# FFN down projections by Strassen's scheme (seven block products in place of eight) in a two-layer hybrid step

**Trace summary.** The page is one execution under the profiler, slowest core; times in us unless marked ns, Lnnn a source line. Parts: engine busy times, 40 slices in busy tenths (PEclk is TensorE's granted clock), DMA queues, the critical chain, the costliest instruction groups (busy, mean ns, idle before and its releaser), DMA issues. The chain is left out here.

```text
span 2462.1 us, 46461 instructions
## 1 busy us (share of the span) xinstructions
PE 2408.9 (98%) x19198; PEld 2341.7 (95%) x19198; DVE 1230.9 (50%) x1710; ACT 766.4 (31%) x1131; POOL 269.3 (11%) x194
## 2 busy tenths in 40 slices
PE   8999999998999999999999999999989999999997
PEld 8999999997799999999999999999967999999997
DVE  6434334787545434345754343457865453343456
ACT  4212223435533222223332121233465232221231
POOL 0000003101140000004300000040010400000043
PEclk9999999999999999999999999999999999999998
DMA  4322223211022222223223222232110222222231
GB/s 158 109 84 85 85 77 94 85 61 50 1 61 87 85 78 85 80 83 94 87 77 116 77 85 86 77 103 78 58 36 1 86 77 86 77 85 85 78 94 65
DMA packets 60284, 194.28 MB, mean 79 GB/s; under 512 B 9137, under 2 KB 13489, under 8 KB 60153
## 3 DMA queue, kind: packets, MB, share of 16 engines
q1 hardware_dynamic: 58864, 190.12, 25.1%
q10 hardware_dynamic: 1296, 2.38, 0.3%
HBM read 188.59 MB, written 3.88 MB: 78 GB/s over the span
## 5 line engine op out<-in xcount | busy, mean ns | idle before, releaser
L1493 PE MATMUL ps<-xg_hi,w_hi 128*128 128x288 f32 x3616 | 778.9, 297 | 12.5 <-DVE w_lo L870 11.1
L1493 PE MATMUL ps<-xg_lo,w_hi 128*128 128x288 f32 x3616 | 774.9, 296 | 0.0
L1493 PE MATMUL ps<-xg_hi,w_lo 128*128 128x288 f32 x3616 | 774.7, 296 | 0.0
L1493 PEld LDWEIGHTS ps<-xg_hi,w_hi 128*128 128x128 f32 x3616 | 583.1, 189 | 15.0 <-DVE w_lo L870 11.1
L1493 PEld LDWEIGHTS ps<-xg_lo,w_hi 128*128 128x128 f32 x3616 | 583.3, 189 | 0.0
L1493 PEld LDWEIGHTS ps<-xg_hi,w_lo 128*128 128x128 f32 x3616 | 583.0, 189 | 0.0
L870 DVE TENSOR_TENSOR w_lo<-w_raw,w_hi 128x1024 fp32r<-128x1024 f32 x344 | 427.6, 1244 | 235.4 <-ACT w_hi L576 229.8
L576 ACT ACTIVATE w_hi<-w_raw 128x1024 fp32r<-128x1024 f32 x344 | 360.4, 1049 | 388.6 <-PE ps L1493 388.0
L1493 PE MATMUL ps<-hid_hi,w_hi 128*128 128x288 f32 x1664 | 356.5, 296 | 0.0
L1493 PE MATMUL ps<-hid_lo,w_hi 128*128 128x288 f32 x1664 | 356.4, 296 | 0.0
L1493 PE MATMUL ps<-hid_hi,w_lo 128*128 128x288 f32 x1664 | 356.2, 296 | 0.0
(11 more groups left out here) (223 smaller groups left out, 1597.2 us busy)
## 6 DMA issues: line engine op xcount, KB each, us to landing
w_raw<-w_all SPq DMA_DIRECT2D x344, 512.0 KB, 3.6
h<-x_t ACTq DMA_DIRECT2D x8, 288.0 KB, 7.6
y_t<-y SPq DMA_DIRECT2D x16, 144.0 KB, 1.9
uq_w<-uq SPq DMA_DIRECT2D x2, 768.0 KB, 5.3
p_raw<-p_t SPq DMA_DIRECT2D x2, 576.0 KB, 6.5
ukv_w<-ukv SPq DMA_DIRECT2D x2, 384.0 KB
ckv<-ckv_c SPq DMA_DIRECT2D x2, 256.0 KB, 5.3
ckv_o<-ckv SPq DMA_DIRECT2D x2, 256.0 KB, 3.8
```

Of the source, the lines that this page charges most:

```text
L1493: ins = pe.matmul(ps[:, bank(u) + c, 0:HALF], w, m[:, k, c * HALF:(c + 1) * HALF], start=(k == kts[0] and i == 0), stop=(k == kts[-1] and ...
```

**Timings so far.**

- Time, median of 3: 2464.92 us
- Profiled execution, its span: 2462.1 us
- PE busy: 2408.9 us (98%), 19198 matmuls
- DVE busy: 1230.9 us (50%)
- ACT busy: 766.4 us (31%)
- POOL busy: 269.3 us (11%)
- `w_lo` splits on VectorE, x344: 427.6 us, 1244 ns each
- `w_hi` splits on ScalarE, x344: 360.4 us, 1049 ns each
- adds of a down tile into `h`, x96: 72.8 us, 758 ns each
- DMA, mean: 79 GB/s

**Task.**

```python
def swiglu(u, w_up, w_down):
    gate, val = jnp.split(u @ w_up, 2, axis=-1)
    return (jax.nn.silu(gate) * val) @ w_down

def layer_forward(x, p_i, pos, past, w, lb):
    h = x + 0.5 * swiglu(rmsnorm(x, w['ffn1_norm']), w['ffn1_up'], w['ffn1_down'])
    a = rmsnorm(h, w['mix_norm']) @ w['w_in']
...
    h = h + jnp.concatenate([o_mla, o_swa, o_hg], axis=-1) @ w['w_out']
    h = h + 0.5 * swiglu(rmsnorm(h, w['ffn2_norm']), w['ffn2_up'], w['ffn2_down'])
    gate = jax.nn.sigmoid(rmsnorm(h, w['ple_norm']) @ w['ple_gate'])
    h = h + gate * (p_i @ w['ple_proj'])
```

**Modification.** In each of the 8 groups of eight tiles, the down product (1024 hidden features by 1024 outputs by 576 tokens) is cut into four pairs of output tiles. For a pair, the hidden tiles are cut in two halves of four, the outputs in two tiles and the tokens in two halves of 288. This makes a 2x2 by 2x2 block product, and it is computed with Strassen's scheme in Winograd's form: 7 block products of 4 hidden tiles each (12 matmuls of 288 columns) in place of 8. The four sums of weight blocks per pair (`S1` to `S4`, 128x512 each) are made by GpSimd from the raw chunks; the sums of hidden blocks (`T1` to `T4`) are made by GpSimd as the hidden tiles come, and split by ScalarE and VectorE. A pair has seven weight blocks (three and a half chunks of 128x1024) to be split, where it had two chunks. Each block product has a PSUM bank of its own, and VectorE adds it at once into the one to four quarters of `h` that it belongs to (`PRODUCTS`). The loops of the FFN on ScalarE and VectorE are unrolled. The loads of some inputs (`mask_f`, `p_raw`, the caches) are moved to later places, because their tiles now hold other data earlier. The groups of six tiles are computed as before.

```diff
+SPLIT = 8
+OPS = 7
+B11, T1, B21, B22, T3, T2, T4 = range(OPS)
+PARTS = 6
+PAIR_ITEMS = 4
+PRODUCTS = (("P1", 0, "A11", B11, (0, 1, 2, 3)), ("P5", 0, "S1", T1, (1, 3)), ("P2", 1, "A12", B21, (0,)),
+            ("P3", 1, "S4", B22, (1,)), ("P6", 2, "S2", T2, (1, 2, 3)), ("P4", 2, "A22", T4, (2,)),
+            ("P7", 3, "S3", T3, (2, 3)))
+OPENS = 25
+GROUP_STEPS = 26
...
+    def pair(f, g, q):
+        for i in range(2):
+            load(f"{f}.{g}.down{2 * q + i}", 2 * (q % 2) + i)
+            use(f"{f}.{g}.down{2 * q + i}")
+        before = PARTS * PAIR_NO[f, g, q]
+        for i in range(PAIR_ITEMS):
+            items[f"{f}.{g}.pair{q}.{i}"] = len(items)
+            freed.append(("part", before + 2 * i + 2) if i < 3 else ("made", len(uses)))
...
 
+        w_raw = place("w_raw", [P, RAW_SLOTS, CHUNK_W])
         dense_at = top[0]
+        raw_at = dense_at - RAW_SLOTS * CHUNK_W * 4
+        raw_s = [place(f"raw_s{i}", [P, 8, CHUNK_W // 2], at=raw_at + i * RAW_SLOTS * CHUNK_W * 4) for i in range(2)]
+        ops_lo_at = dense_at + 4 * CHUNK_W * 4
+        ops_lo = place("ops_lo", [P, OPS, SPLIT // 2, HALF], F32R, at=ops_lo_at)
+        ops_raw = place("ops_raw", [P, OPS, SPLIT // 2, HALF], at=ops_lo_at)
+        keep = place("keep", [P, SPLIT // 2, TOK], at=ops_lo_at + OPS * (SPLIT // 2) * HALF * 4)
...
+            def split_hi(layer, n):
+
+                s, name = n % W_SLOTS, ITEM[n]
+                at = pair_item(name)
+                if at is None:
+                    place, no = RAW[name]
+                    act.wait_ge(raw_in[place].sem, raw_in[place].at(layer, 16 * no))
+                else:
+                    f, g, q, i = at
+                    for half in range(2):
+                        place, no = RAW[f"{f}.{g}.down{2 * q + half}"]
+                        act.wait_ge(raw_in[place].sem, raw_in[place].at(layer, 16 * no))
+                    act.wait_ge(s_done.sem, s_done.at(layer, 4 * pair_at(f, g, q) + (1, 3, 3, 4)[i]))
+                if n >= W_SLOTS or layer:
+                    signal, count = FREED[(n - W_SLOTS) % N_CH]
+                    signal = made if signal == "made" else part_made
+                    act.wait_ge(signal.sem, signal.at(layer - (n < W_SLOTS), count))
+                if at is None:
+                    act.activation(w_hi[:, s, :], raw_home(name), ACT.Copy).then_inc(whi_ready.sem, 1)
+                else:
+                    count = len(ITEM_PARTS[i])
+                    act.activation(item_slot(w_hi, n, count), item_raw(q, i), ACT.Copy).then_inc(whi_ready.sem, 1)
...
+                    def combined(t):
+
+                        k, done = t % 4, 16 * split_group(f, g) + (t + 1 if t < 4 else 4 + 3 * (t - 3))
+                        which = slice(T1, T1 + 1) if t < 4 else slice(T3, T4 + 1)
+                        act.wait_ge(t_done.sem, t_done.at(L, done))
+                        act.activation(m.ops_hi[:, which, k, :], ops_raw[:, which, k, :], ACT.Copy) \
+                           .then_inc(ops_t_hi.sem, 1)
...
+            def split_lo(layer, n):
+
+                s, at = n % W_SLOTS, pair_item(ITEM[n])
+                dve.wait_ge(whi_ready.sem, whi_ready.at(layer, n + 1))
+                if at is None:
+                    dve.tensor_tensor(w_lo[:, s, :], raw_home(ITEM[n]), w_hi[:, s, :].bitcast(F32),
+                                      ALU.subtract).then_inc(wlo_ready.sem, 1)
+                else:
+                    _, _, q, i = at
+                    count = len(ITEM_PARTS[i])
+                    dve.tensor_tensor(item_slot(w_lo, n, count), item_raw(q, i),
+                                      item_slot(w_hi, n, count).bitcast(F32), ALU.subtract).then_inc(wlo_ready.sem, 1)
+
...
+            def add_product(L, f, g, q, j):
+
+                i, v0, t = OPS * q + j, US[f"{f}.{g}.down0"], 2 * q
+                parts = PRODUCTS[j][4]
+                by = parts[1] - parts[0] if len(parts) > 1 else 1
+                to = h[:, t:t + 2, :].rearrange("p t (a n) -> p (t a) n", n=HALF)[:, parts[0]:parts[-1] + 1:by, :]
+                src = ps[:, product_bank(v0, i), 0:HALF].unsqueeze(1).to_broadcast([P, len(parts), HALF])
+                if j < PARTS:
+                    dve.wait_ge(part_made.sem, part_made.at(L, PARTS * pair_at(f, g, q) + j + 1))
+                else:
+                    dve.wait_ge(made.sem, made.at(L, v0 + 2 * q + 2))
+                if i == OPENS + 1:
+                    dve.wait_ge(drained.sem, drained.at(L, v0 + 5))
+                elif i:
+                    dve.wait_ge(h_step.sem, h_step.at(L, GROUP_STEPS * split_group(f, g) + min(i, GROUP_STEPS)))
+                ins = dve.scalar_tensor_tensor(to, src, 0.5, to, ALU.mult, ALU.add)
+                if i == OPENS:
+                    ins.then_inc(drained.sem, 5)
+                elif i == OPS * (KD // 2) - 1:
+                    ins.then_inc(drained.sem, 3)
+                else:
+                    ins.then_inc(h_step.sem, 1)
...
+                    def combined(t):
+
+                        k = t % 4
+                        which = slice(T1, T1 + 1) if t < 4 else slice(T3, T4 + 1)
+                        dve.wait_ge(ops_t_hi.sem, ops_t_hi.at(L, SPLIT * split_group(f, g) + t + 1))
+                        dve.tensor_tensor(ops_lo[:, which, k, :], ops_raw[:, which, k, :],
+                                          m.ops_hi[:, which, k, :].bitcast(F32), ALU.subtract) \
+                           .then_inc(ops_ready.sem, 1)
...
+                    if split:
+                        for q in range(KD // 2):
+                            n = CH[f"{f}.{g}.pair{q}.0"]
+                            step(L, n)
+                            add_product(L, f, g, q, 0)
+                            if q == 0:
+                                combined(SPLIT - 1)
+                            add_product(L, f, g, q, 1)
+                            step(L, n + 1)
+                            add_product(L, f, g, q, 2)
+                            add_product(L, f, g, q, 3)
+                            step(L, n + 2)
+                            add_product(L, f, g, q, 4)
+                            add_product(L, f, g, q, 5)
+                            step(L, n + 3)
+                            add_product(L, f, g, q, 6)
...
+            def combine_weights(L, f, g, q):
+
+                raw, p = raw_s[q % 2], pair_at(f, g, q)
+                W = lambda name: raw[:, quarter(q, name), :]
+                for half in range(2):
+                    place, no = RAW[f"{f}.{g}.down{2 * q + half}"]
+                    pool.wait_ge(raw_in[place].sem, raw_in[place].at(L, 16 * no))
+                steps = (("S1", "A21", "A22", ALU.add, 0), ("S2", "S1", "A11", ALU.subtract, 2),
+                         ("S4", "A12", "S2", ALU.subtract, 1), ("S3", "A21", "A11", ALU.subtract, 3))
+                for no, (to, x, y, op, i) in enumerate(steps):
+                    if q:
+                        pool.wait_ge(wlo_ready.sem, wlo_ready.at(L, CH[f"{f}.{g}.pair{q - 1}.{i}"] + 1))
+                    if no in (1, 2):
+                        pool.wait_ge(s_done.sem, s_done.at(L, 4 * p + no))
+                    pool.tensor_tensor(W(to), W(x), W(y), op).then_inc(s_done.sem, 1)
+
+            def combine_hidden(L, f, g, t):
+
+                k, done = t % 4, 16 * split_group(f, g) + (t if t < 4 else 4 + 3 * (t - 4))
+                pool.wait_ge(prod_done.sem, prod_done.at(L, hid_before(f, g) + t + 1))
+                if t < 4:
+                    pool.tensor_tensor(ops_raw[:, T1, k, :], keep[:, k, HALF:TOK], keep[:, k, 0:HALF],
+                                       ALU.subtract).then_inc(t_done.sem, 1)
+                    return
+                part = lambda o: ops_raw[:, o, k, :]
+                first, second = (p_raw[:, t % 2, cols] for cols in token_half)
+                pool.tensor_tensor(part(T3), keep[:, k, HALF:TOK], second, ALU.subtract).then_inc(t_done.sem, 1)
+                pool.wait_ge(t_done.sem, t_done.at(L, done + 1))
+                pool.tensor_tensor(part(T2), keep[:, k, 0:HALF], part(T3), ALU.subtract).then_inc(t_done.sem, 1)
+                pool.wait_ge(t_done.sem, t_done.at(L, done + 2))
+                pool.tensor_tensor(part(T4), first, part(T2), ALU.subtract).then_inc(t_done.sem, 1)
+
+            def ffn(L, f):
+                for g in range(2):
+                    for t in range(SPLIT):
+                        if t == SPLIT - 2:
+                            combine_weights(L, f, g, 0)
+                        combine_hidden(L, f, g, t)
+                    for q in range(1, KD // 2):
+                        combine_weights(L, f, g, q)
+
             for L, m in enumerate(arenas):
+                ffn(L, "ffn1")
                 squares(L, 0, lambda t: pool.wait_ge(drained.sem, drained.at(L, US[f"ffn1.2.down{t}"] + 1)),
...
+            def down_pair(L, f, g, q):
+
+                grp, v0 = split_group(f, g), US[f"{f}.{g}.down0"]
```

(182 more changed lines are left out.)

166 lines of the change are left out of this document (64 added, 102 removed).

**After the run.** The kernel now needs 2.2% less time.

The kernel after takes 2409.97 us (median of 4 executions, 2406.61 to 2412.24), the kernel before 2464.58 us beside it (4 executions). The ratio is 0.9777, with a 95% interval of 0.9764 to 0.9789: 54.6 us less. The prediction had 37.9 us less. Its range began at 2411 us, one microsecond above the median.

What follows compares the result with a forecast made beforehand. TensorE was taken to bound the down stages: 2465 us, less 51 us for removed matmuls, plus 14 us of new TensorE waits, gave 2428 us. Predicted 2427 us, range 2411 to 2455.

Steps and rivals of the forecast that it cites:

- TensorE sets the time of a down stage, and 48 fewer matmuls per group are worth 51 us: Down stages: TensorE busy 49.00 of 49.00 us; 384 matmuls become 336 per group, 6.4 us each, 51 us over 8 groups.
- GpSimd and VectorE exclude each other: Down stages: GpSimd's sums conflict with VectorE's splits; an add took 2.49 us beside a split, 1.43 us beside a PSUM read.
- The conflict costs VectorE 1 to 1.5 us per pair of output tiles: Down stages: GpSimd's four sums per pair slow VectorE by 1 to 1.5 us, a few us behind in a group.
- VectorE needs about 10.8 us per pair before any conflict: Down stages: splits 4.4 us, seven adds 5.3 us, and gaps give about 10.8 of TensorE's 11.2 us per pair.
- So VectorE falls behind TensorE in each pair, and TensorE waits 1.7 us per group, 14 us in all: Down stages: VectorE's lag is mostly absorbed by early splits and eight PSUM banks; TensorE's new waits are 1.7 us per group.
- the sums of hidden tiles at the start of the stage: Start of each down stage: T sums of the last hidden tile, counted within TensorE's 1.7 us of waits per group.
- The slower case, full serialisation at 2523 us: Down stages: VectorE and GpSimd serialise nearly fully, 10.8 + 5.1 us per pair, 63.6 us per group; slower given 0.08.

**Where the prediction was right and where it failed.**

The main cause of the outcome is the count of matmuls: 8 groups with 336 matmuls in place of 384, at 133.3 ns each, are 51.2 us. Shown by leaving one of eight hidden tiles out of the kernel before, with nothing else of the change: 2413.34 us, 51.0 us less than before, where the change itself took 2409.97 us. Putting the same number of matmuls back into the changed kernel, with all sums, splits and adds kept, brought it to 2460.4 us. So the gain is the count and not anything else in the change.

- **TensorE sets the time of a down stage, and 48 fewer matmuls per group are worth 51 us.** Right. The down stages went from 51.20 us to 44.87 us (45.21 us in one).
- **GpSimd and VectorE exclude each other when both read two operands from SBUF (the on-chip memory), and adds from PSUM (the matmuls' accumulators) do not conflict.** Right as a mechanism. Splits stretched up to 2.34 us for 1.22, and with the sums replaced by fills, which read nothing, the longest was 1.57 us and the median 1221 ns. The Trainium skill says the same in "SBUF — State Buffer", section "Who interferes with whom": a VectorE instruction with two SBUF inputs contends with a GpSimd instruction that reads SBUF, not with one that only writes, and the second to start is blocked until the first ends. This case's traces agree.
- **The conflict costs VectorE 1 to 1.5 us per pair of output tiles.** Nearly right. The splits of the groups of eight took 172.9 us in sum, where 96 of 1.22 us and 32 of 0.68 us would be 138.9 us: 1.06 us per pair.
- **VectorE needs about 10.8 us per pair before any conflict.** This is the step that failed. The sizes of the splits (3.5 x 1.23 = 4.3 us, put at 4.4) and of the adds (5.3 us) were right, and about 1.1 us of gaps was put on top. In a full queue there are none: an instruction starts about 0.07 us before the recorded end of the last (a split of 1.21 us at 140.09, the next instruction at 141.23). A pair took 10.14 us with the conflict in it (135.68 to 145.82 us), and two of its splits were stretched, by 0.88 us together, so without the conflict it is about 9.3 us.
- **So VectorE falls behind TensorE in each pair, and TensorE waits 1.7 us per group, 14 us in all.** Wrong, because it rests on that step. With 10.8 us and the conflict, VectorE would need 11.8 us or more against TensorE's 11.2 us. In the trace it needs 10.1 against 11.1 us, and it catches up in the stage. TensorE lost 0.44 us per down stage (0.79 us in one) and 0.1 us behind each, 4.7 us in all, measured against the kernel with fills in place of the sums. How much of it is the conflict and how much is sums that are ready late was not separated. It is waits for splits early in the stage and for the last adds at its end. For the sums of hidden tiles at the start of the stage, which the prediction also charged, the trace shows no wait of TensorE.
- **What was not in the sum.** The block products run at 132.2 ns per matmul for 133.3 ns in the old order, in the runs where TensorE has no wait: 336 x 1.1 ns = 0.38 us per group, 3.0 us in all. In the profiled execution one up stage also ran 2.4 us faster. The sum with the measured terms, from 2464.9 us: - 51.2 + 4.7 - 3.0 = 2415.4 us, and two executions without a fast stage took 2414.5 and 2414.8 us. The median of 2410 us lies about 5 us below it. One fast stage was seen in the trace of the longest execution; that the shorter ones had two or three is inferred from their times and not shown, and the cause of these stages stays open.
- **The slower case, full serialisation at 2523 us.** It did not happen. With each weight sum made twice, GpSimd went from 21.1 to 39.2 us busy of a 44.8 us stretch, a pair took 13.8 us, and the kernel took 2516.2 us. That this is near 2523 us is a coincidence: it took twice the sums, and the limit there was GpSimd's own chain and not VectorE's.

The direction and the main term were therefore forecast for the right reason. What failed was the comparison of periods: it decides whether a helper, conflict included, falls behind TensorE, and 1.5 us too much on VectorE's side turned the answer round.

**What to carry to other kernels.**

When TensorE is busy for the whole stage, a scheme that removes one product in eight gives nearly its full share, even where it more than doubles VectorE's work, as long as each helper's period per block, with its conflicts, stays under TensorE's (here 10.1 us for VectorE against 11.1 us). Read a helper's period from a full queue in a trace, without gaps added by hand. Don't charge stretched instructions to the end time one by one: compare periods, and if a helper's is longer, multiply the difference. That product is a lower bound (8.1 us of the 12.6 us that a group grew with each sum made twice). The margin has a sharp edge: doubling GpSimd's sums took the kernel from 2410 to 2516 us, so such a change should be tried with the helper's load raised before more is built on it.

**What the runs showed of the hardware that was not expected.**

- At a granted clock of full speed (2.4 GHz), matmuls of 288 columns with a weight load each run at three different steady paces: 133.3 ns in the old order (gaps of 131, 131, 131 and 140 ns, repeated), 132.2 ns for the block products, and 130.0 ns (gaps of 129 and 131 ns) for a whole up stage of 768 matmuls in one execution of the kernel after, where the same stage of the same kernel took 133.4 ns in two others. The pace held from the start of that stage to its end. The kernel with each sum made twice had it too, in the same stage behind the third group (99.95 us), and in no other. What chooses it was not found. It makes 2.5 us per stage, and the kernel after varies by more between executions (2406.6 to 2414.8 us) than the one before (2463.7 to 2465.1 us).
- A GpSimd fill of 128x512 took 526 ns, each of the 128 times between 517 and 535 ns, while VectorE was busy for 39 of 45 us beside it; a sum of the same size took 1.30 us at the median and up to 2.20 us.
- With each weight sum made twice, TensorE had waits of up to 3.0 us in the down stages. Its granted clock was then 0.98 over the up stages behind the fifth and seventh groups, in which it never waited and which took 104.0 us for 102.5 us, and 0.992 over the whole run for 0.997.
